# Four of the sixteen first modulation sums as one-column TensorE products

### What does this kernel compute?

```python
D_MODEL = 1024; SEQ = 1024; D_FF = 2816; N_MOD = 9

def rms_norm(x, g):
    y = x * lax.rsqrt(jnp.mean(x * x, axis=-1, keepdims=True) + RMS_EPS)
    return y * g

def modulate(h, shift, scale):
    return h * (1 + scale[:, None, :]) + shift[:, None, :]

def swiglu(h, w_gate, w_up, w_down):
    return (jax.nn.silu(h @ w_gate) * (h @ w_up)) @ w_down

c_act = jax.nn.silu(c)
mod = c_act @ w_ada + b_ada                      # 9 vectors of 1024
sh1, sc1, ga1, sh2, sc2, ga2, sh3, sc3, ga3 = jnp.split(mod, N_MOD, axis=-1)
h = modulate(rms_norm(x, g_ffn1), sh1, sc1)      # the opening
x = x + 0.5 * ga1 * swiglu(h, w_gate1, w_up1, w_down1)
...                                              # mixer and second SwiGLU
```

### What does the change do?

The sums of weight tiles 2, 3, 4 and 5 (scale and shift of feature tiles 1 and 2) leave VectorE. TensorE makes each as eight f32 products of 128x128 weights with one column of `c_act`, into a column of a PSUM bank; the four tiles are laid out anew on the host for that. They stand where fill products stood: one in place of the six fills ahead of the first group, two in place of the fifteen behind it, one in place of the five behind the second group; of the eleven ahead of the third group five are left. ScalarE reads the sums from PSUM, and the scale of tile 2 moves ahead of the last three squares of the second half.

```diff
+ADA_ON_PE = (2, 3, 4, 5)
-ADA0 = 2 * NT
+ADA0 = 2 * NT - len(ADA_ON_PE)
-START = [("c", 0), ("r", 0), ("r", 1), ("c", 1)]
+START = [("c", 0), ("r", 0), *(("e", e) for e in ADA_ON_PE), ("r", 1), ("c", 1)]
+def ada_summed(e):
+    return sum(i not in ADA_ON_PE for i in range(e + 1))
...
+        ps_ada = ps[:, 7, 0:2 * NT]
...
             def scale_first(n):
                 act.wait_ge(s_root, 1)
-                act.wait_ge(s_ada_used, 2 * n + 1)
-                act.activation(nrm_a[:, 0, n:n + 1], mods[:, SC1, n:n + 1], ACT.Identity, bias=g_one[:, n:n + 1],
+                if 2 * n in ADA_ON_PE:
+                    act.wait_ge(s_start, START_AT["e", 2 * n])
+                    total = ps_ada[:, 2 * n:2 * n + 1]
+                else:
+                    act.wait_ge(s_ada_used, ada_summed(2 * n))
+                    total = mods[:, SC1, n:n + 1]
+                act.activation(nrm_a[:, 0, n:n + 1], total, ACT.Identity, bias=g_one[:, n:n + 1],
                                scale=gains[:, 0, n:n + 1]).then_inc(nsem["ab"], 1)
...
-            for j in range(NT + 2, 2 * NT):
+            for j in range(NT + 2, NT + 5):
+                square_first(j)
+            scale_first(2)
+            for j in range(NT + 5, 2 * NT):
                 square_first(j)
             root_first(1)
-            scale_first(2)
             shift_first(2)
...
-            ada_first_sum(2)
-            ada_first_sum(3)
             scaled_x(0, 1)
             squares_added(1, 1)
             x_low(0, *FIRST_Q[1])
             for i in range(2, NT):
                 squares_added(1, i)
-            ada_first_sum(4)
             reciprocal_first(1)
-            ada_first_sum(5)
             scaled_x(0, 2)
...
             spread_root(0)
-            busy(6, 0)
+            def ada_product(e):
+                pe.wait_ge(s_ada[e], 16)
+                for k in range(NT):
+                    mm = pe.matmul(ps_ada[:, e:e + 1], ada_first[e][:, k * P:(k + 1) * P], c_act[:, k:k + 1], start=k == 0, stop=k == NT - 1,
+                                   skip_group_check=True)
+                mm.then_inc(s_start, 1)
+            pe.wait_ge(s_c, 2)
+            ada_product(2)
...
                     if m == 0:
-                        busy(15, 6)
+                        pe.wait_ge(nsem["ab"], 2)
+                        ada_product(3)
+                        pe.wait_ge(s_mods, 2)
+                        ada_product(4)
                     if m == 1:
-                        busy(5, 6)
+                        pe.wait_ge(nsem["ab"], 3)
+                        ada_product(5)
                         stat_first(1)
                         busy(3, 6)
                         spread_root(1)
-                        busy(11, 6)
+                        busy(5, 6)
+                        pe.wait_ge(s_mods, 3)
```

More of the change, by code:

```diff
@@ L694, in ada_tile @@
                     if e >= NT:
-                        sp.wait_ge(s_ada_used, e - NT + 1)
+                        if e - NT in ADA_ON_PE:
+                            sp.wait_ge(s_start, START_AT["e", e - NT])
+                        else:
+                            sp.wait_ge(s_ada_used, ada_summed(e - NT))
                     sp.dma_start(ada_first[e % NT], aps["ada0"][e]).then_inc(s_ada[e % NT], 16)
@@ L1027, in scale_first @@
                 act.wait_ge(s_root, 1)
-                act.wait_ge(s_ada_used, 2 * n + 1)
-                act.activation(nrm_a[:, 0, n:n + 1], mods[:, SC1, n:n + 1], ACT.Identity, bias=g_one[:, n:n + 1],
+                if 2 * n in ADA_ON_PE:
+                    act.wait_ge(s_start, START_AT["e", 2 * n])
+                    total = ps_ada[:, 2 * n:2 * n + 1]
+                else:
+                    act.wait_ge(s_ada_used, ada_summed(2 * n))
+                    total = mods[:, SC1, n:n + 1]
+                act.activation(nrm_a[:, 0, n:n + 1], total, ACT.Identity, bias=g_one[:, n:n + 1],
                                scale=gains[:, 0, n:n + 1]).then_inc(nsem["ab"], 1)
             def shift_first(n):
-                act.wait_ge(s_ada_used, 2 * n + 2)
-                act.activation(mods[:, SH1, n:n + 1], mods[:, SH1, n:n + 1], ACT.Identity, bias=b_ada[:, SH1, n:n + 1]).then_inc(s_mods, 1)
+                if 2 * n + 1 in ADA_ON_PE:
+                    act.wait_ge(s_start, START_AT["e", 2 * n + 1])
+                    total = ps_ada[:, 2 * n + 1:2 * n + 2]
+                else:
+                    act.wait_ge(s_ada_used, ada_summed(2 * n + 1))
+                    total = mods[:, SH1, n:n + 1]
+                act.activation(mods[:, SH1, n:n + 1], total, ACT.Identity, bias=b_ada[:, SH1, n:n + 1]).then_inc(s_mods, 1)
             def spread_first(h):
@@ L2777, in layout @@
     out["ada0"] = np.stack([scale_t, shift_t], axis=1).reshape(2 * NT, P, D)
+    for e in ADA_ON_PE:
+        first = (SC1, SH1)[e % 2] * D + e // 2 * P
+        out["ada0"][e] = wa[:, first:first + P].reshape(NT, P, P).transpose(1, 0, 2).reshape(P, D)
     out["wg1"], out["wu1"] = cols(A["w_gate1"][0]), cols(A["w_up1"][0])
```

### What does the profiler show before the change?

How to read it: one execution, slowest core, us unless ns; L and a number is a source line. 1 busy time by engine, 2 the same in 40 slices (tenths; PEclk the granted TensorE clock), 3 DMA queues, 4 the chain that set the end, 5 groups by cost and what they waited for, 6 DMA issues and landing times.

```text
span 1102.1 us, 13867 instructions; the slowest of 8 cores (1097.9 to 1102.1 us)
## 1 busy us (share of the span) xinstructions
PE 1072.8 (97%) x5209; PEld 896.3 (81%) x5209; DVE 775.3 (70%) x1041; ACT 501.6 (46%) x756; POOL 273.9 (25%) x208
## 2 busy tenths in 40 slices
PE   6999999999999999999999999999999999999997
PEld 5778788888888888887788887888999768878786
DVE  4998956766777675569898685640246997578896
ACT  4544433233323333433436543431027866667775
POOL 0000355555555555100001203464000045400000
PEclk8999999999999999999999999999999999999999
DMA  8820647566665753696645751132166910189990
GB/s 266 281 77 1 230 162 252 198 210 220 207 233 187 242 184 122 196 299 195 197 164 172 227 194 53 48 115 53 39 182 216 343 63 1 40 262 342 346 327 21
DMA packets 64306, 197.37 MB, mean 179 GB/s; under 512 B 6640, under 2 KB 7920, under 8 KB 57200
## 3 DMA queue, kind: packets, MB, share of 16 engines
q1 hardware_dynamic: 64240, 196.49, 53.9%
HBM read 173.14 MB, written 21.23 MB: 176 GB/s over the span
## 4 chain that ended last, share of the span: by engine, by line
PE 79%; DVE 10%; DMA 6%; issue 2%; ACT 2%; SPq 1%; ACTq 0%; DVEq 0%
PE ps L2305 11%; PE ps L2307 11%; PE ps L2306 11%; PE ps L2413 4%; PE ps L2414 4%; PE ps L2415 4%; PE ps L2531 4%; PE ps L2533 4%; PE ps L2532 4%; PE ps L2660 3%; PE ps L2262 2%; PE ps L2264 2%; PE ps L2263 2%; DMA f_main<-act_d 2%; PE ps L2572 2%
## 5 line engine op out<-in xcount | busy, mean ns | idle before, releaser
L2305 PE MATMUL ps<-r_main,r_z 128*128 128x512 f32 x616 | 241.0, 391 | 2.8 <-DVE r_main L1539 1.6
L2306 PE MATMUL ps<-r_main,r_z 128*128 128x512 f32 x616 | 239.8, 389 | 0.0
L2307 PE MATMUL ps<-r_main,r_z 128*128 128x512 f32 x616 | 239.8, 389 | 0.0
L1380 POOL TENSOR_TENSOR r_z<-f_main,r_z 128x512 fp32r<-128x512 f32 x103 | 146.1, 1419 | 255.5 <-ACT r_z L843 255.5
L843 ACT CAST r_z<-f_main 128x512 fp32r<-128x512 f32 x127 | 77.7, 620 | 171.3 <-PE ps L2307 135.4
L2305 PEld LDWEIGHTS ps<-r_main,r_z 128*128 128x128 f32 x616 | 115.7, 188 | 30.3 <-DVE r_main L1539 3.7
L1969 DVE TENSOR_TENSOR tile_float32r<-tile_float,tile_float32r 128x1024 fp32r<-128x1024 f32 x106 | 124.8, 1226 | 15.1 <-ACT tile_float32r L1123 14.8
L2307 PEld LDWEIGHTS ps<-r_main,r_z 128*128 128x128 f32 x616 | 115.7, 188 | 24.3
L2306 PEld LDWEIGHTS ps<-r_main,r_z 128*128 128x128 f32 x616 | 115.8, 188 | 23.6
L2413 PE MATMUL ps<-r_main 128*128 128x512 f32 x308 | 120.4, 391 | 1.4 <-DVE r_main L1776 1.4
L2415 PE MATMUL ps<-r_main 128*128 128x512 f32 x308 | 119.8, 389 | 0.0
(11 more groups left out here) (295 smaller groups left out, 1932.8 us busy)
## 6 DMA issues: line engine op xcount, KB each, us to landing
tile_float<-in_w_tail SPq DMA_DIRECT2D x53, 1024.0 KB, 9.9
f_main<-in_ada SPq DMA_DIRECT2D x56, 512.0 KB, 7.0
act_d<-f_main SPq DMA_DIRECT2D x77, 256.0 KB, 2.1
f_main<-act_d SPq DMA_DIRECT2D x35, 512.0 KB, 5.8
f_main<-in_wg SPq DMA_DIRECT2D x10, 1024.0 KB, 6.4
f_main<-in_wu SPq DMA_DIRECT2D x10, 1024.0 KB, 7.2
f_w<-in_wo SPq DMA_DIRECT2D x20, 512.0 KB, 4.8
f_r<-in_ada SPq DMA_DIRECT2D x16, 512.0 KB, 14.9
```

The costliest lines, as they stand in the source:

```text
L1380: pool.tensor_tensor(prod_lo_t[slot], source_of(g), prod_hi_t[slot].bitcast(F32), ALU.subtract).then_inc(s["wl"], 1)
L2305: pe.matmul(out, wh, hi, start=start, stop=False, skip_group_check=True)
L2306: pe.matmul(out, wh, lo, start=False, stop=False, skip_group_check=True)
L2307: return pe.matmul(out, wl, hi, start=False, stop=stop, skip_group_check=True)
```

### What were the times without the change?

| what | value |
|---|---|
| profiled execution | 1103.91 us |
| its span on the slowest core (core 4) | 1102.1 us |
| spans of the 8 cores | 1097.9 to 1102.1 us |
| TensorE (PE) busy | 1072.8 us (97%) |
| VectorE (DVE) busy | 775.3 us (70%) |
| ScalarE (ACT) busy | 501.6 us (46%) |
| GpSimd (POOL) busy | 273.9 us (25%) |
| chain that ended last | PE 79%, DVE 10%, DMA 6% |

### What was expected?

Bound: early, waits through the load of x's second half (lands 28.18 us); later TensorE, busy 97%. First sum +0.8 us and slow first group about +2 us, put at +2 to +3 us on 1104.6, gave 1107 us, range 1103 to 1111.

### What happened to the run time?

Run time went up by 0.69%.

The kernel after the change is slower: the ratio to the kernel before is 1.0069 (95% interval 1.0053 to 1.0085), or 1112.16 and 1112.56 us against a mean of 1104.5 us of five runs before, +7.9 us. (The median of all seven runs, 1133.72 us, holds five in which cores of one die ran at a lower clock than the rest; they are left out.)

The account below looks back on a forecast made before the run.

Parts of the forecast that it names:

- the four sums taken from VectorE would be worth almost nothing: In the first 58 us, taking about 4 x 1.2 us of sums from VectorE gains almost nothing.
- the kernel waits for no weight sum of VectorE in its first 58 us: In the first 58 us, waits run through the load of x's second half, not VectorE's weight sums; no separate size.
- a sum of eight products would cost 3.7 us at the low clock or 2.1 us at the full one: On TensorE, each moved sum needs eight one-column f32 products: 3.7 us at low clock, 2.1 us at full clock.
- the first sum would cost +0.8 us ahead of the first group: Ahead of the first group, the first sum replaces six fills of 2.91 us: +0.8 us.
- the clock would rise later, with the first group partly at half speed: In the first group, one-column products delay the clock's rise, leaving most of the group at half speed: about +2 us.
- the term for the sums behind the first group: Behind the first group: second group's shift, needed by VectorE before squares, then products 4 and 5; no separate time given.
- the strongest rival: Clock falls between one-column products, second and third groups at half speed, column sums 8 to 10 us late: about 1114 us.
- the places of the sums in TensorE's order: On TensorE, products 4 and 5 stand ahead of the second half's column sums; no separate size.

### Why the prediction failed

The forecast was 1107 us, +2 to +3 us, with 1111 us as the upper bound; measured were 1112.4 us (mean of 1112.16 and 1112.56), ratio 1.0069 (1.0053 to 1.0085). The main cause of the measured outcome is that the four sums put TensorE itself on the chain of waits, from 23.8 to 47.6 us, through the wait for a weight tile ahead of them and through sums and groups that ran in large part at 1.2 GHz; the third group of first products starts at 50.21 instead of 41.18 us. With the same four sums streamed as 128 equal columns, and moved (two ahead of the first group, two behind the spread of the second root), the kernel took 1.0008 (0.9999 to 1.0017) of the time before. Of the 6.9 thousandths, the wider products (with the six opening fills back) gave back 3.4, and moving the sums as well another 2.7, each known to about 2; 0.8 stayed, where the third group still started 1.3 us after its split was done, behind two sums.

- That the four sums taken from VectorE would be worth almost nothing was right. VectorE's busy time fell by 3.8 us, and with the four sums moved and streamed as 128 columns the way from the first square of the second half to VectorE's split of the third group took 12.18 us, against 12.22 us before: without its sums VectorE was no earlier. They had stood under the load of the second half and under the wait for ScalarE's root. That the kernel waits for no weight sum of VectorE in its first 58 us was too wide, though: it holds for these four, but from 39 to 57 us the chain before the change runs through six later ones, 1.14 us each; what taking those away would give was not run.
- That a sum of eight products would cost 3.7 us at the low clock or 2.1 us at the full one came close: 3.55 to 3.58 and 1.84 us.
- That the first sum would cost +0.8 us ahead of the first group failed: the group started at 27.20 instead of 23.83 us, +3.4 us. The term left out that TensorE takes its work in order and now waits for weight tile 2: it stood 1.95 us until that tile landed, near 23.8 us, where the fills that the sum replaced waited for nothing. (0.5 us of the 3.4 were there already: the spread of the first root ran that much later in this execution.)
- That the clock would rise later, with the first group partly at half speed, was right, but its price was put in the wrong place. The group took 4.2 instead of 3.2 us, +1.0 us against the +2 us forecast. And leaving out the fills alone, with all sums on VectorE, put the first two groups at the low clock and cost nothing (ratio 1.000, 0.9988 to 1.0012): a group off the chain may run slowly.
- The step that failed most is the term for the sums behind the first group. The prediction named them (tile 3's, which holds the shift that VectorE needs before it adds squares, and those of tiles 4 and 5 ahead of the column sums), but gave them no time: its +2 to +3 us are the first sum and the first group alone. After the change VectorE's split of the second group waited for the shift and came at 34.34 instead of 30.28 us, +4.1 us, and the column sums started at 43.12 instead of 35.67 us, +7.5 us. Alone on TensorE, the sums of tiles 4 and 5 made the kernel 6.2 thousandths slower, those of tiles 2 and 3 3.5 thousandths.
- The fall of the clock between the one-column products had been kept for the strongest rival (second and third groups at half speed, column sums 8 to 10 us late, about 1114 us). It came true in part: the clock was 0.50 from 34 to 40 us, the sum of tile 4 took 3.58 us and the second group 4.4 us where it had taken 2.9, but the third group ran at the full clock, and part of the lateness was the order of the work, so that its time came near the measured one partly by luck. The three fills and the spread behind them ran slowly as well and took 1.63 and 1.79 us where they had taken 0.90 and 1.12 us.
- That the places of the sums in TensorE's order count beside the clock was half seen: what stands behind a sum was named, but not when its tile lands. With tiles 4 and 5 alone on TensorE, TensorE waited 6.75 us for tile 4's load, the clock fell in that wait, the second group started 5.8 us after its split was done, and the ratio was 1.0062 (1.0046 to 1.0079).

The clock by itself is a matter of what TensorE had done. With the four sums moved and one column it was 1.00 from 38 to 44 us, fell behind the two sums that stand there and was 0.50 from 46 to 50 us, while the engine was busy in 3.90 of 4 us; with 128 columns in the same places it stayed at 1.00. From 24 to 34 us it was 0.50 with one column (busy in 9.50 of 10 us) and 1.00 with 128 (9.09 us), but there the two profiled executions had parted already under the fills ahead of the sums (0.50 and 0.74 from 20 to 22 us), so that this stretch alone does not show the cause. The Trainium skill, page "TensorE: Matmul & The Clock Gate", section "What's actually happening", says that "the default state is throttled, and activity releases the throttle". These two runs agree that the clock follows what the engine does, and they show that the profile's busy time alone does not tell which level it has.

What stays open: how the 2.6 or 2.7 thousandths that moving the sums gave divide between the waits for tile 2 and tile 4 was not run by itself, nor how much of the 3.4 thousandths belongs to the six opening fills, which came back together with the 128 columns. Moving tiles 4 and 5 alone, with one column and the clock falling behind them, gained nothing that could be measured (1.0078, 1.0056 to 1.01).

### What carries over to other kernels?

A fill product was free here because it waits for nothing and nothing waits for it (leaving fills out changed nothing: 1.000); useful work put in its place has an operand that lands at some time and a reader, and an engine that works in order passes both waits on to everything behind it. So look up when the operand lands before choosing the place, and compare it with the time at which the work behind is ready. And price a small product by the clock that it leaves as well as by its own time: here 128 equal columns in place of one made a sum 0.1 to 0.2 us longer at the full clock and the kernel with the moved sums 3.5 thousandths faster.

### What did the runs show of the hardware?

- Eight f32 products of 128x128 weights took 1.84 us with one column and 1.94 to 2.05 us with 128 columns at the full clock: the width of the streamed operand hardly counted there.
- One-column f32 products show TensorE busy without a gap (6.00 of 6.00 us from 24 to 30 us after the change, together with the first group) at a granted clock of 0.50. Busy time and clock have to be read side by side.
- In a wait of 6.75 us for a load (with only tiles 4 and 5 summed on TensorE) the clock fell from 1.00 to 0.50, and it was still 0.50 from 34 to 40 us, through a one-column sum and most of a group of full-width matmuls. The Trainium skill, page "TensorE: Matmul & The Clock Gate", section "Loop structure matters more than you think", gives a long wait for a DMA between matmuls as what makes the engine run cold; this run agrees.
